# Sparse attention with the values stationary, and the softmax factor applied to the exponentials

## What was changed

The order of the units alternates between the two groups. VectorE forms gate over sum of each unit as soon as its exponentials are there (`factor`), and scales the exponentials with it in place; the transpose waits for that. The compressed branch gets its factor in `cp`, ahead of its transpose. In the values product the values (64 columns) are stationary and the turned exponentials (128 columns) move, so that the result comes out transposed: group 0 in partitions 0 to 63, group 1 in 64 to 127 of `ob`, one pair of units in every second step, with `ET` in four buffers. All three branches accumulate in PSUM. The transposes of `oa`, the tiles `oa` and `Tm` and the VectorE work on them are gone; `ob` is copied out directly (`o_upper`, `o lo`; `o0` keeps the first token tile). The rows of the branch weight and the mask `bm` are reordered on the host to fit.

```diff
...
     t.Ex = [at(f"Ex{i}", n0 + (16.5, 18.5, 14.5)[i], [128, 2, S]) for i in range(3)]
-    t.ET = [at(f"ET{i}", n0 + 20.5 + 2 * i, [128, 4, 128]) for i in range(2)]
-    t.oa = [at(f"oa{i}", n0 + 24.5 + 2 * i, [128, 512]) for i in range(2)]
-    t.Tm = at("Tm", n0 + 28.5, [128, 512])
+    t.ET = [at(f"ET{i}", n0 + 20.5 + 2 * i, [128, 4, 128]) for i in range(4)]
+    t.o0 = at("o0", n0 + 28.5, [128, 4, 128])
     t.Sw = at("Sw", n0 + 30.5, [128, 2, 16, 32])
...
-    units = [(tt, hd) for tt in range(2) for hd in range(8)]
+    units = [(tt, 4 * gr + j) for tt in range(2) for j in range(4) for gr in range(2)]
...
         if tt:
-            pe.wait_ge(*on("Tm", 7))
-        product(t.ob[:, :], t.cpT[:, :], t.VC[:, :, :], names=[("o cmp", tt)])
+            pe.wait_ge(*on("o0 out"))
+        for j in range(4):
+            product(t.ob[:, j * 128:j * 128 + 128], t.VC[:, 2 * j:2 * j + 2, :].rearrange("p a d -> p (a d)"), t.cpT[:, :],
+                    j == 0, False)
         yield
...
         nk = units[u][0] + 1
-        pe.wait_ge(*on("exp", u))
+        pe.wait_ge(*on("Ex scaled", u))
         pe.wait_ge(*on("cpT out", units[u][0]) if u % 8 == 0 else on("ET", u - 1))
...
     def values(u):
         tt, hd = units[u]
-        gr, nk = hd // 4, tt + 1
-        pe.wait_ge(*on("ET", u))
-        if u % 4 == 0:
-            pe.wait_ge(*on("oa cmp", tt) if u % 8 == 0 else on("Tm", u - 1))
+        j, nk = hd % 4, tt + 1
+        for v in (u - 1, u):
+            pe.wait_ge(*on("ET", v))
         for a in range(2):
             for k in range(nk):
-                product(t.ob[:, ((hd % 4) * 2 + a) * 64:((hd % 4) * 2 + a) * 64 + 64], t.ET[u % 2][:, a * nk + k, :],
-                        t.qkv[k][:, 896 + 256 * a + 64 * gr:896 + 256 * a + 64 * gr + 64], k == 0, k == nk - 1,
-                        [("pv", u)] * (a == 1 and k == nk - 1))
+                for gr in range(2):
+                    last = a == 1 and k == nk - 1
+                    product(t.ob[64 * gr:64 * gr + 64, j * 128:j * 128 + 128],
+                            t.qkv[k][:, 896 + 256 * a + 64 * gr:896 + 256 * a + 64 * gr + 64],
+                            t.ET[(u - 1 + gr) % 4][:, a * nk + k, :], False, last, [("pv", u)] * (last and gr))
...
                     probs_turned(s - 2)
-                if 8 * tt <= s - 3:
+                if 8 * tt <= s - 3 and s % 2 == 0:
                     values(s - 3)
...
                     pe.wait_ge(*on("orr", k - 2))
+                if k == 1:
+                    pe.wait_ge(*on("o lo", 1))
                 product(b[:, 0:256], t.STt[k % 2][:, 0:128], t.vr[0][:, vs])
...
             yield 2
-            if hd == 0:
-                heads_turned("oaT", t.oa, 4, lambda tt: ("oa", tt))
             yield 1
...
     for tt in range(2):
-        pe.wait_ge(*on("free", ("oaT", tt, 0)))
+        pe.wait_ge(*on("o lo", tt))
     short_rows("ya0", t.oah, t.oal)
...
-    units = [(tt, hd) for tt in range(2) for hd in range(8)]
+    units = [(tt, 4 * gr + j) for tt in range(2) for j in range(4) for gr in range(2)]
     lw = st[:, 384:416].rearrange("p (t h a) -> p t h a", t=2, a=2)
...
         act.wait_ge(*on("ExT", u))
-        if u >= 2:
-            act.wait_ge(*on("pv", u - 2))
-        act.op.activation(t.ET[u % 2][:, 0:n, :], t.tp[:, 0:n * 128].rearrange("p (k s) -> p k s", k=n),
+        if u >= 4:
+            act.wait_ge(*on("pv", (u - 4) | 1))
+        act.op.activation(t.ET[u % 4][:, 0:n, :], t.tp[:, 0:n * 128].rearrange("p (k s) -> p k s", k=n),
                           ACT.Copy).then_inc(*at("act_out", ("ET", u)))
...
                     ret_turned("kr", 1)
+            if tt == 0:
+                act.wait_ge(*on("pv", 7))
+                act.op.activation(t.o0[:, :, :], t.ob[:, :].rearrange("p (k s) -> p k s", k=4), ACT.Copy).then_inc(
+                    *at("act_out", ("o0 out",)))
+    def o_upper():
+        act.wait_ge(*on("pv", 15))
+        act.op.activation(t.oah[:, :, tok(1)], t.ob[:, :].rearrange("p (k s) -> p k s", k=4), ACT.Copy).then_inc(
+            *at("act_small", ("o hi", 1)))
+        act.wait_ge(*on("o0 out"))
+        act.op.activation(t.oah[:, :, tok(0)], t.o0[:, :, :], ACT.Copy).then_inc(*at("act_small", ("o hi", 0)))
...
     weave(nsa(), back)
-    heads_upper("oaT", 4, t.oah)
+    o_upper()
...
-    units = [(tt, hd) for tt in range(2) for hd in range(8)]
+    units = [(tt, 4 * gr + j) for tt in range(2) for j in range(4) for gr in range(2)]
     lw = st[:, 384:416].rearrange("p (t h a) -> p t h a", t=2, a=2)
...
         dve.op.tensor_tensor(r, r, gates[:, tt, :, 0], ALU.mult).then_inc(*at("dve_small"))
+        dve.op.tensor_tensor(t.cs[:, :, :], t.cs[:, :, :], bc(m01, [128, 8, 15], 1), ALU.mult).then_inc(*at("dve_small"))
+        await_own()
         if tt:
             dve.wait_ge(*on("cpT", 0))
-        dve.op.tensor_tensor(t.cp[:, :].rearrange("p (h c) -> p h c", h=8), t.cs[:, :, :], bc(m01, [128, 8, 15], 1),
+        dve.op.tensor_tensor(t.cp[:, :].rearrange("p (h c) -> p h c", h=8), t.cs[:, :, :], bc(r, [128, 8, 15], 2),
                              ALU.mult).then_inc(*at("dve_small", ("cp", tt)))
...
         yield 2
-        dve.wait_ge(*on("o cmp", tt))
-        await_own()
-        dve.op.tensor_tensor(t.oa[tt][:, :].rearrange("p (h d) -> p h d", h=8),
-                             t.ob[:, :].rearrange("p (h d) -> p h d", h=8), bc(r, [128, 8, 64], 2),
-                             ALU.mult).then_inc(*at("dve_out", ("oa cmp", tt)))
...
         n = 2 * (units[u][0] + 1)
-        copied([("ET", u)], t.ET[u % 2][:, 0:n, :], t.tp[:, 0:n * 128].rearrange("p (k s) -> p k s", k=n),
-               ("ExT", u), *([("pv", u - 2)] if u >= 2 else []))
+        copied([("ET", u)], t.ET[u % 4][:, 0:n, :], t.tp[:, 0:n * 128].rearrange("p (k s) -> p k s", k=n),
+               ("ExT", u), *([("pv", (u - 4) | 1)] if u >= 4 else []))
...
-    def values(u):
+    def factor(u):
         tt, hd = units[u]
-        hs = slice(hd - 3, hd + 1)
+        f = wq[:, tt, hd, :]
         dve.wait_ge(*on("exp", u))
-        dve.op.reciprocal(wq[:, tt, hs, :], lw[:, tt, hs, :]).then_inc(*at("dve_small"))
+        dve.op.reciprocal(f, lw[:, tt, hd, :]).then_inc(*at("dve_small"))
         await_own()
-        dve.op.tensor_tensor(wq[:, tt, hs, :], wq[:, tt, hs, :], gates[:, tt, hs, 1:3], ALU.mult).then_inc(
-            *at("dve_small"))
+        dve.op.tensor_tensor(f, f, gates[:, tt, hd, 1:3], ALU.mult).then_inc(*at("dve_small"))
         await_own()
-        dve.wait_ge(*on("pv", u))
-        dve.op.tensor_tensor(heads_of(t.Tm[:, :]), heads_of(t.ob[:, :]),
-                             bc(wq[:, tt, hs, :].rearrange("p h a -> p (h a)"), [128, 8, 64], 2), ALU.mult).then_inc(
-            *at("dve_out", ("Tm", u)))
-        dst = heads_of(t.oa[tt][:, (hd - 3) * 64:(hd + 1) * 64])
-        four = t.Tm[:, :].rearrange("p (h a d) -> p h a d", h=4, a=2)
-        await_own("dve_out")
-        dve.op.tensor_tensor(dst, dst, four[:, :, 0, :], ALU.add).then_inc(*at("dve_small"))
-        await_own()
-        dve.op.tensor_tensor(dst, dst, four[:, :, 1, :], ALU.add).then_inc(
-            *at("dve_small", *([("oa", tt)] * (hd == 7))))
+        e = t.Ex[u % 3][:, :, 0:128 * (tt + 1)]
+        dve.op.tensor_tensor(e, e, bc(f, [128, 2, 128 * (tt + 1)], 2), ALU.mult).then_inc(
+            *at("dve_small", ("Ex scaled", u)))
...
                     probs_out(s - 2)
-                if 8 * tt <= s - 3 and (s - 3) % 4 == 3:
-                    values(s - 3)
+                if 8 * tt <= s - 1 < 8 * tt + 8:
+                    factor(s - 1)
                 if s < 8 * tt + 8:
...
+    for tt, src in ((1, t.ob[:, :].rearrange("p (k s) -> p k s", k=4)), (0, t.o0[:, :, :])):
+        lower([("o lo", tt)], t.oal[:, :, tok(tt)], src, t.oah[:, :, tok(tt)], ("o hi", tt))
     mv = st[:, 128:144].rearrange("p (h t c) -> p h t c", h=4, t=2)
...
             yield 2
-            if hd == 0:
-                heads_lower("oaT", 4, t.oal, t.oah)
             if 0 <= k < 4:
...
         w = arrays[name][layer]
+        if name == "w_nsa_branch":
+            w = w.reshape(2, 4, 64, D).transpose(1, 0, 2, 3).reshape(512, D)
         b = w[k0 * 128:(k0 + kk) * 128, :][:, np.asarray(cs)]
...
     put("m01", seen.astype(f).reshape(2, 128, 16).transpose(1, 0, 2))
-    put("bm", (np.arange(120)[:, None] // 15 == np.arange(8)[None, :]).astype(f))
+    put("bm", (np.arange(120)[:, None] // 15 == np.array([0, 4, 1, 5, 2, 6, 3, 7])[None, :]).astype(f))
     put("w2k", np.tile(a["cmp_w2_k"][0].reshape(2, 128, 1, 64), (1, 1, 2, 1)).transpose(1, 0, 2, 3))
...
```

## The program it belongs to

```python
def nsa_attention(q, k_cmp, v_cmp, k_slc, v_slc, k_win, v_win, gates, pe_k, w1_k, w2_k, pe_v, w1_v, w2_v):
    ...
    s_cmp = jnp.einsum('bshgd,bchd->bhgsc', qg, kc).astype(jnp.float32) * scale
    p_cmp = masked_softmax(s_cmp, mask_cmp)
    o_cmp = jnp.einsum('bhgsc,bchd->bshgd', p_cmp.astype(vc.dtype), vc)
    ...
        p = masked_softmax(s.reshape(B, H, G, Q_BLOCK, top_n * SLC_BLOCK), mask)
        return jnp.einsum('bhgqm,bhqmd->bqhgd', p.astype(vg.dtype), ...)
    ...
    p_win = masked_softmax(s_win, jnp.asarray(win_mask)[None, :, None, None])
    o_win = jnp.einsum('bnhgqk,bnkhd->bnqhgd', p_win.astype(vb.dtype), vb).reshape(B, S, H, G, dh)
    g = gates.reshape(B, S, H, G, 3)
    o = g[..., 0:1] * o_cmp + g[..., 1:2] * o_slc + g[..., 2:3] * o_win
    return o.reshape(B, S, NSA_HEADS * dh)

        y_a = o_a @ w_nsa_branch[layer]
```

## Baseline

| | |
|---|---|
| time, median of 3 runs | 1244.72 us (1244.35 to 1245.98) |
| span of the profiled execution | 1242.9 us |
| TensorE busy | 1239.0 us, 100% of the span |
| VectorE / ScalarE / GpSimd busy | 957.8 / 722.1 / 422.0 us |
| 85 to 185 us: TensorE / VectorE / ScalarE busy | 100.00 / 62.25 / 48.97 us |
| 85 to 185 us: granted clock of TensorE | 1.00 throughout |
| attention units: transposes of the exponentials | from 94.4 to 161.6 us |
| reciprocal of 8 sums on VectorE, and product with the gates | 193 and 167 ns |
| weight split on ScalarE, 2048 columns (`whi`) | 1.91 us |

### Profiler output for the unedited kernel

How to read it: one execution, slowest core, us unless ns; L and a number is a source line. 1 busy time by engine, 2 the same in 40 slices (tenths; PEclk the granted TensorE clock), 3 DMA queues, 4 the chain that set the end, 5 groups by cost and what they waited for, 6 DMA issues and landing times.

```text
span 1242.9 us, 17085 instructions
## 1 busy us (share of the span) xinstructions
PE 1239.0 (100%) x6634; PEld 1061.2 (85%) x6634; DVE 957.8 (77%) x1377; ACT 722.1 (58%) x1023; POOL 422.0 (34%) x338
## 2 busy tenths in 40 slices
PE   9999999999999999999999999999999999999999
PEld 8988788888888889888888888888988888888887
DVE  6875667677887478986878888986898597888895
ACT  7755545376765365577836555546457674655552
POOL 0010012039892069377420112008746750012100
PEclk9999999999999999999999999999999999999999
DMA  9753334555555448644554554465855454555442
GB/s 360 274 195 136 136 119 169 173 199 187 197 179 201 170 170 267 214 155 176 175 210 175 183 190 162 176 220 185 289 180 193 154 174 165 203 183 190 162 166 114
DMA packets 39008, 233.75 MB, mean 188 GB/s; under 512 B 4752, under 2 KB 5392, under 8 KB 13072
## 3 DMA queue, kind: packets, MB, share of 16 engines
q1 hardware_dynamic: 38928, 232.67, 53.4%
HBM read 225.31 MB, written 1.05 MB: 182 GB/s over the span
## 4 chain that ended last, share of the span: by engine, by line
PE 100%; DVE 0%; issue 0%; POOL 0%; POOLq 0%
PE ps L657 19%; PE ps L564 18%; PE ps L566 18%; PE ps L565 18%; PE ps L662 10%; PE ps L569 6%; PE ps L583 2%; PE ps L625 1%; PE ps L624 1%; PE ps L623 1%; PE ps L725 1%; PE ps L1209 1%; PE ps L700 0%; PE ps L893 0%; PE ps L810 0%; PE ps L811 0%
## 5 line engine op out<-in xcount | busy, mean ns | idle before, releaser
L1299 ACT ACTIVATE whi<-raw 128x2048 fp32r<-128x2048 f32 (+1 forms) x212 | 400.2, 1891 | 115.0 <-PE ps L566 101.5
L2052 DVE TENSOR_TENSOR wlo<-raw,whi 128x2048 fp32r<-128x2048 f32 x168 | 388.0, 2315 | 90.0 <-ACT whi L1299 89.3
L1885 POOL TENSOR_TENSOR wlo<-raw,whi 128x512 fp32r<-128x512 f32 x176 | 229.1, 1337 | 88.6 <-ACT whi L1299 85.6
L657 PE MATMUL ps<-hh,whi 128*128 128x512 f32 x1056 | 255.8, 391 | 0.0
L657 PEld LDWEIGHTS ps<-hh,whi 128*128 128x128 f32 x1056 | 193.0, 188 | 36.5
L564 PE MATMUL ps<-whi,hh 128*128 128x512 f32 (+1 forms) x504 | 201.3, 399 | 0.0
L566 PE MATMUL ps<-whi,hh 128*128 128x512 f32 (+1 forms) x504 | 195.5, 388 | 0.0
L565 PE MATMUL ps<-wlo,hh 128*128 128x512 f32 (+1 forms) x504 | 195.1, 387 | 0.0
L1857 POOL TENSOR_TENSOR st<-st,sm 128x1 f32<-128x1 f32 (+2 forms) x28 | 45.2, 1614 | 391.5 <-DVE st L2106 228.0
L662 PEld LDWEIGHTS ps<-hh,wlo 128*128 128x128 f32 x1056 | 137.8, 191 | 6.7
L662 PE MATMUL ps<-hh,wlo 128*128 128x256 f32 x1056 | 139.8, 282 | 0.0
(11 more groups left out here) (348 smaller groups left out, 2061.6 us busy)
## 6 DMA issues: line engine op xcount, KB each, us to landing
raw<-in_w SPq DMA_DIRECT2D x202, 1024.0 KB, 4.9
raw<-in_w SPq DMA_DIRECT2D x12, 256.0 KB, 6.7
gain<-in_bias SPq DMA_DIRECT2D x12, 256.0 KB, 5.0
kst<-kh SPq DMA_DIRECT2D x16, 128.0 KB, 2.8
qst<-qh SPq DMA_DIRECT2D x16, 128.0 KB, 2.3
raw<-in_w SPq DMA_DIRECT2D x2, 560.0 KB, 10.8
x<-in_x SPq DMA_DIRECT2D x4, 256.0 KB, 5.7
gain<-in_rows SPq DMA_DIRECT2D x2, 512.0 KB, 5.6
```

Of the source, the lines that this page charges most:

```text
L657: pe.op.matmul(o[:, :], wh[:, k, c], t.hh[:, k, :, :], start=k == 0, stop=False, skip_group_check=True)
L1299: act.op.activation(t.whi[i % NHI][:, c], t.raw[i % NRAW][:, c], ACT.Copy).then_inc(*at("act_hi", ("hi", i)))
L1885: pool.op.tensor_tensor(t.wlo[i % NRAW][:, half(k)], t.raw[i % NRAW][:, half(k)], t.whi[i % NHI][:, half(k)].bitcast(F32), ALU.subtract).t ...
L2052: dve.op.tensor_tensor(t.wlo[i % NRAW][:, c], t.raw[i % NRAW][:, c], t.whi[i % NHI][:, c].bitcast(F32), ALU.subtract).then_inc(*at("dve_lo ...
```

## On the chip

The edit hardly moved the run time (+0.41%).

The changed kernel takes 1249.27 us (median of 5 runs, 1248.86 to 1250.1), the kernel before in the same rounds 1244.62 us. The ratio is 1.0041 with a 95% interval of 1.003 to 1.0051: slower by 0.3 to 0.5%, and outside the range that was predicted.

What follows compares the result with a forecast made beforehand. The prediction took TensorE to bound the kernel: 5.3 us saved less about 4.2 us of stalls, 1 us faster, inside 0.2%. It named 1243.4 us, range 1239.6 to 1247.6.

Steps and rivals of the forecast that it cites:

- TensorE sets the time, so what it is spared counts in full: Whole kernel: TensorE is busy for the whole span, so time spared there counts fully, and so does every new wait.
- 5.3 us are spared: 4.4 by the values, 0.9 by the transposes of oa: Attention on TensorE: 96 values instructions fall from about 9.7 to 5.3 us; eight transposes of oa go, 0.9 in pace.
- a row of 32 small products: Profile row of 32 TensorE instructions alternating column halves, 64 columns each: 1.16 us, 0.036 each, read as halves overlapping.
- 0.11 us a pair: Values product on TensorE: estimated time of two instructions on two column halves at 128 moving columns, 5.3 us in all.
- The first tile has slack: First token tile of the attention: the factor's wait on VectorE was given no stall of TensorE.
- the length of a loop: Per unit: maximum (0.69), two exponentials (1.0) and factor (1.1), nearly 3 us, against TensorE's step of 3.3 before, 2.9 after.
- About 4.2 us of stalls in the second tile: Second token tile: 2.3 us weight splits on VectorE twice hold the next factor 1.5 to 2 us behind TensorE.
- the smaller lags: Second token tile: delays of TensorE besides the two held factors, adding one more us.
- The way to the other side: Every split lands in the loop, 3.8 us a unit; TensorE waits 8 or more: 1247.5 us; slower by over 0.2%: 0.17.

## Looking back

### Why the prediction was wrong

The main cause: the transposes on TensorE now wait for a factor that stands in VectorE's fixed order behind weight splits. Without the factor, with all else of the change in place, the kernel took 1241.66 us, against 1249.27 us with it: 7.6 us, where the prediction had 4.2. The factor alone, put into the kernel before, made 1244.17 us into 1253.19 us.

- **TensorE sets the time, so what it is spared counts in full.** Right. With the factor left out, the changed stretches are 3.6 us shorter in the trace, and the kernel was 2.5 us faster than before (ratio 0.9981, 0.9971 to 0.999); between the two stand the small losses under "The rest".

- **5.3 us are spared: 4.4 by the values, 0.9 by the transposes of oa.** The direction was right, the first term too large. The transposes of `oa` gave 0.87 us, the values 0.49 (foreseen: 1.6) in the first tile and 2.28 in the second, together 2.8 us. The halves overlap, as the prediction had read from a row of 32 small products, and its 0.11 us a pair was right: each further instruction takes 0.055 us for 128 columns, and one on the whole array 0.11 us. But each of the eight groups costs a fixed 0.15 us on top: eight instructions take 0.59 us and sixteen 1.03, 6.5 us in all instead of 5.3. And the old ones took 9.4 us instead of 9.7, four of them 0.36 us in the first tile. The way in from the transposes costs 0.31 us instead of 0.22, but eight times instead of sixteen, which comes out nearly even. The row of 32 held the fixed cost once and so hid it. The Trainium skill says in "TensorEngine Tiling (Array Packing)", Key Properties, that a change of the tiling mode drains TensorE; by that rule each group pays on entering and on leaving. The trace agrees in kind, with 0.09 us more on the way in and 0.15 us behind, though no run parts a drain from other costs of the change-over.

- **"The first tile has slack."** This is the step that failed; it put at nothing what measured 5.1 us. The prediction compared the length of a loop (maximum, exponentials, factor: nearly 3 us in the second tile) with TensorE's step, and let the weight splits fall into the loop only in the second tile. In the first tile of the trace the factor of one unit starts 4.8 us behind the end of its exponentials: VectorE sits idle for 2.75 us ahead of a split that waits for ScalarE's 1.91 us, then splits for 2.29 us and copies for 0.75 us. That idle time was in the trace before as well, and TensorE did not stop there, since its transposes wanted nothing that stood behind the split. TensorE stopped twice in this tile, by the starts for 2.1 and 1.1 us. With the factor ahead of the splits in the first tile alone the kernel took 1246.47 us, 2.8 less; the long stop and the low clock were gone, and a late copy stopped TensorE for 1.1 us in their place.

- **What the sum did not have: the clock.** Behind the stop of 1.94 us (2.1 by the starts) TensorE's granted clock was 0.50 (1.2 GHz) from about 104.0 to 107.4 us. The same sequence, from the transposes to the fourth matmul of the weight stream, takes 3.63 us there and 2.07 us two steps later (from 112.94 us), at a clock of 1.00, so 1.6 us were lost by the clock. The Trainium skill puts it so, in "TensorE: Matmul & The Clock Gate", Part 1: "the default state is throttled, and activity releases the throttle." The trace agrees in kind, a fall behind a stop and a return while TensorE works. Both stops (2.1 and 1.1 us) plus the clock are 4.8 of the 5.1 us that the factor cost in the first tile (the units of tile 1 took 52.76 us with it and 47.68 without).

- **About 4.2 us of stalls in the second tile.** Too many: there the factor cost 2.5 us (33.15 against 30.67 us). The mechanism was the foreseen one. Two factors stand behind a split and a copy, and by the starts these held TensorE for 0.75 us each, where 1.5 to 2 us were foreseen; the smaller lags came to 0.9 us, close to the one foreseen. The stretch as a whole came out nearly even, 0.2 us longer than before.

- **The rest.** The order of the PSUM banks was not looked at. Two transposes fewer turned the rotation by two places, and 90 us later a product waited 0.9 us for a bank that an addition still read. With the rotation turned back this wait was gone, the stretch around it 1.1 us shorter in the trace, and the kernel took 1247.81 us instead of 1249.27. Another VectorE operation ahead of the compressed transpose costs 0.2 us of waiting. It is half of the 0.4 us by which the changed kernel is late at the first attention stretch; 0.1 us of them are there 10 us after the start, and for the last 0.1 no run shows a cause. The prediction's own sum, 5.3 less 4.2 from 1244.7 us, gives 1243.6 us rather than the 1243.4 us that it names.

- **The way to the other side** that was named, every split in the loop of the second tile and 1247.5 us, had the right mechanism but the wrong tile: the second lost 2.5 us where it gave 8 or more, and its time was still too low.

In sum: 3.6 us spared, 7.6 paid for the factor (5.1 in the first tile, 2.5 in the second), about 1.1 for the banks and 0.4 ahead of the first stretch make 5.5 us; the spans differ by 5.4, the medians by 4.65.

### What to carry to other kernels

When a result starts to be waited for that was not before, look at what stands ahead of it in its engine's order, idle time included, and not at how long it takes. Idle time ahead of an instruction is a wait that everything behind it in that engine's order inherits. On a TensorE that never stopped before, the stop of 2.1 us cost 3.7 us here, since the work behind it ran at half the clock. And if operations that took a buffer in turn are removed, check who gets which buffer later on.

### What the runs showed of the hardware that was not expected

The granted clock fell to 0.50 behind stops of 1.94 us (changed kernel), 1.88 us (changed kernel with the order of the banks turned back) and 2.23 us (factor added to the kernel before), and stayed at 1.00 behind stops of 1.45, 1.12 and 0.97 us. It did not fall at once: behind the stop of 1.88 us TensorE worked for another 1.2 us at 1.00 first. It was back at 1.00 some 3.5 to 4.7 us behind the end of the stop; the work in between ran at about half pace (3.63 us for what took 2.07 us at 1.00).

Float32 products with 64 stationary columns, alternating between the two column halves, cost 0.055 us for each further instruction with 128 columns moving. Over 128 stationary columns an instruction took 0.11 us with 64 columns moving, and 0.215 us with 256. But a group of them costs a fixed 0.15 us on its way out and 0.09 us more on its way in than the old ones. So a pair of units gained 0.12 us with groups of eight (0.49 us over the four pairs of the first tile) and 0.57 us with groups of sixteen (2.28 us over four pairs).
